# The order of VectorE's sums where the merge of a two-mixer encoder block begins

## What was changed

Only `dve_merge` and one wait in `pe_seven` are changed. At the beginning of each merge VectorE makes the weight sums S3 and S1 of pair 2 behind the gated products of `ua` 0, where merged tile 0 and T4 stood, S2 and T1 in between those of `ub` 1 and `ua` 1, and then T4, merged tile 0 and merged tile 1. T4 now comes last of the operand sums, so for pair 2 TensorE's P4 waits for it too.

```diff
--- before.py
+++ after.py
@@ -483,6 +483,8 @@
                 e.wait_ge(dve_sum.h, dve_sum.at((key, 'T1')))
             part('P5', Dd, s1_, X.T['T1'], True)
             e.wait_ge(dve_seven.h, dve_seven.at((key, 'u3')))
+            if prev is None and t1:
+                e.wait_ge(dve_sum.h, dve_sum.at((key, 'T4')))
             part('P4', C, a22, X.T['T4'], False)
             e.wait_ge(dve_seven.h, dve_seven.at((key, 'c22')))
             e.wait_ge(dve_sum.h, dve_sum.at((key, 'S4')))
@@ -1578,15 +1580,15 @@
             e.wait_ge(dve_sum.h, dve_sum.at((key, 'T3')))
             dve_t(e, key, X, 'T2', X.WT['T3'], X.W11, ALU.add)
             up('ua', 0)
-            merged(0)
-            e.wait_ge(dve_sum.h, dve_sum.at((key, 'T2')))
-            dve_t(e, key, X, 'T4', X.W21, X.WT['T2'], ALU.subtract)
+            for name in ('S3', 'S1'):
+                dve_s(e, key, ('ma', s, 2), ('mb', s, 2), X, name)
             up('ub', 1)
+            dve_s(e, key, ('ma', s, 2), ('mb', s, 2), X, 'S2')
             dve_t(e, key, X, 'T1', X.W12, X.W11, ALU.subtract)
             up('ua', 1)
+            dve_t(e, key, X, 'T4', X.W21, X.WT['T2'], ALU.subtract)
+            merged(0)
             merged(1)
-            for name in ('S3', 'S1', 'S2'):
-                dve_s(e, key, ('ma', s, 2), ('mb', s, 2), X, name)
             for fc in range(2, 16):
                 dve_gates7(e, s, fc)
                 if fc > 2:
```

## What the kernel has to compute

```python
proj = h @ w_in                                    # (B,T,IN_WIDTH), h is (8,2048,2048)
(..., ma, mb) = jnp.split(proj, ...)               # ma, mb: 2048 columns each
...
merged = jax.nn.sigmoid(ma) * (y_a @ w_up_a) + jax.nn.sigmoid(mb) * (y_b @ w_up_b)
return merged @ w_o                                # w_up_a, w_up_b: (1024, 2048)
```

## The kernel as it stood

| what | us |
|---|---|
| median of the two runs | 3909.3 |
| lowest and highest run | 3677.97 and 4140.62 |
| the profiled execution | 3683.44 |
| its span on the slowest core (core 4) | 3682.1 |
| spans of the eight cores | 3671.7 to 3682.1 |
| TensorE busy | 3527.2 (96%) |
| VectorE busy | 1778.8 (48%) |
| ScalarE busy | 961.3 (26%) |
| GpSimd busy | 374.5 (10%) |

### Its profile

One profiled execution on the slowest core, in us unless ns is written; L12 is line 12 of the kernel. 1 busy time (PEld: TensorE's weight loads), 2 busy tenths in 40 slices (PEclk: granted clock), 3 DMA queues, 4 the chain that ended last, 5 costly groups with the idle time before them and its releaser, 6 DMA issues.

```text
span 3682.1 us, 50544 instructions; the slowest of 8 cores (3671.7 to 3682.1 us)
## 1 busy us (share of the span) xinstructions
PE 3527.2 (96%) x17776; PEld 1633.8 (44%) x17776; DVE 1778.8 (48%) x2720; ACT 961.3 (26%) x1394; POOL 374.5 (10%) x712
## 2 busy tenths in 40 slices
PE   3699999999999999999999999999999999999995
PEld 1355544444444444444444444444444444444442
DVE  1254445554555353544555445555555536353543
ACT  2255545111141020200144545511114101010111
POOL 1111110111001011110110000011100010101010
PEclk8799999999999999999999999999999999999998
DMA  9966654656849556545496443344484464645543
GB/s 210 161 109 107 102 95 79 104 104 107 187 75 150 102 121 103 108 76 97 85 181 130 69 69 65 55 73 82 84 183 77 72 93 75 96 78 79 92 71 95
DMA packets 112993, 377.61 MB, mean 103 GB/s; under 512 B 12656, under 2 KB 13168, under 8 KB 111728
## 3 DMA queue, kind: packets, MB, share of 16 engines
q0 software_dynamic: 101952, 331.82, 52.7%
q1 hardware_dynamic: 10800, 42.57, 4.0%
HBM read 672.56 MB, written 16.78 MB: 187 GB/s over the span
## 4 chain that ended last, share of the span: by engine, by line
PE 92%; DMA 3%; DVE 2%; ACT 1%; issue 1%; another core or an unknown queue 0%; POOL 0%; DVEq 0%; ACTq 0%; POOLq 0%
PE PB L444 42%; PE PB L459 36%; PE PB L500 6%; DMA WR<-w_ada_l 3%; PE PB L773 3%; PE PB L506 1%; PE PB L582 1%; PE PB L515 1%; PE PB L525 0%; PE PB L623 0%; PE PB L929 0%; DVE R L1773 0%; PE PB L653 0%; PE PB L573 0%; PE PB L642 0%
## 5 line engine op out<-in xcount | busy, mean ns | idle before, releaser
L444 PE MATMUL PB<-R,WR 128*128 128x512 bf16 x7456 | 1658.7, 380 | 8.2 <-ACT R L960 4.6
L444 PEld LDWEIGHTS PB<-R,WR 128*128 128x128 bf16 x7456 | 722.2, 98 | 863.9 <-issue 24.4
L459 PE MATMUL PB<-R,WR 128*128 128x512 bf16 x3520 | 795.8, 379 | 0.0
L459 PE MATMUL PB<-R 128*128 128x512 bf16 x2640 | 607.1, 380 | 7.2 <-DVE R L1502 5.5
L459 PEld LDWEIGHTS PB<-R,WR 128*128 128x128 bf16 x3520 | 342.6, 98 | 417.2 <-issue 6.7
L459 PEld LDWEIGHTS PB<-R 128*128 128x128 bf16 x2640 | 258.3, 98 | 320.6 <-issue 10.7
L1764 DVE SCALAR_TENSOR_TENSOR R<-PB,CS,R 128x1024 f32<-128x1024 f32 x128 | 164.3, 1283 | 415.7 <-PE PB L444 415.7
L1150 ACT ACTIVATE R<-PB 128x512 f32<-128x512 f32 x110 | 65.5, 596 | 689.2 <-PE PB L459 689.1
L500 PE MATMUL PB<-R,WR 128*128 128x512 bf16 x1024 | 226.4, 379 | 6.0 <-DVE R L1564 3.2
L1507 DVE TENSOR_TENSOR R<-PB,R 128x512 f32<-128x512 f32 x110 | 76.0, 691 | 285.6 <-PE PB L459 280.8
L1843 POOL DMA_DIRECT2D WR<-w_in_l x173 | 91.4, 529 | 1050.5 <-PE PB L444 760.4
(11 more groups left out here) (137 smaller groups left out, 2648.1 us busy)
## 6 DMA issues: line engine op xcount, KB each, us to landing
WR<-w_fi_l POOLq DMA_DIRECT2D x176, 512.0 KB, 6.2
WR<-w_in_l POOLq DMA_DIRECT2D x173, 512.0 KB, 6.0
WR<-w_ada_l POOLq DMA_DIRECT2D x96, 512.0 KB, 15.8
WR<-w_fo_l POOLq DMA_DIRECT2D x128, 352.0 KB, 5.2
WR<-w_o_l POOLq DMA_DIRECT2D x32, 512.0 KB, 15.7
R<-xT SPq DMA_DIRECT2D x32, 512.0 KB, 31.7
WR<-xT POOLq DMA_DIRECT2D x32, 512.0 KB, 5.2
outT<-R SPq DMA_DIRECT2D x32, 512.0 KB, 14.6
```

The lines of the kernel that those rows point to most:

```text
L444: ins = e.matmul(out, w[:, kc * 128:(kc + 1) * 128], H(chunks[kc], hf), start=(kc == 0), stop=(kc == nk - 1))
L459: ins = e.matmul(out, lhs[:, k * 128:(k + 1) * 128], rhs(k), start=first and k == 0, stop=k == 7, skip_group_check=not first)
```

## A guess before measuring

TensorE, busy 96% of the span, was the bound, losing time to VectorE's queue order at merge starts. Gains of 4.24 + 4.33 us plus 1.37 for the clock, 9.94, gave 3671 us, the middle of two bases; range 3657 to 3690.

## Timing with the edit

About level: a run takes 0.27% less time than it did.

The changed kernel's median is 3673.91 us (28 runs), that of the kernel before, run beside it, 3684.63 us (27 runs). The ratio is 0.9973 with a 95% interval of 0.9961 to 0.9985: 9.9 us less, between 5.5 and 14.4. (Both kernels also have executions in which a die runs at a lower clock; the medians count them, the ratio leaves them out.) Of before's 27 executions 14 lie at 3677 to 3685 us, with a mean of 3679.9, and one at 3711.96; of the changed kernel's 28 executions 22 lie at 3666 to 3677 us, with a mean of 3672.1. These means are 7.8 us apart, and 9.9 with the one at 3711.96 counted in. So the kernel is faster, and the likely gain is 8 to 10 us. The profiled execution took 3674.85 us, its slowest core 3673.2 us; the eight cores' spans are 3662.0 to 3673.2 us, on average 3668.0 against 3675.9 before.

The account below looks back on a forecast made before the run.

Parts of the forecast that it names:

- Place of the gain: Merge starts: ua1 follows ub1 and P6 follows P1 without gaps; P6 4.24 us earlier in the first merge, 4.33 in the second.
- the rival that P6 waited for something else: First merge: TensorE's wait at 656.15 was for something else ending at the same time; then 3681 us; chance 0.03.
- The work moved back: VectorE's T4 and merged tiles, 4.8 us, fit behind S2 with no new wait, bounded at 0 to 1 us per merge.
- a part is given back at once: Rival: u3 or c22 late for P4 or P3, 1 us per merge, clock's gain lost; 3674 us; chance 0.17.
- The clock: P6 and P7, first merge, core 4: without the wait no clock fall is expected, gaining 1.37 us (bounds 0 to 1.37).
- signs of being wrong: Gap over 1 us before P4 or P3, longer pair 4 wait, new clock fall, or span within 3 us of the old.
- The wait at pair 4: TensorE's 1.72 us wait at 680.77, behind S3 of pair 4, stays and moves with P3 of pair 2.
- the gain of 4.24 us: First merge: P6 starts 4.24 us earlier, 1.34 from the wait before ua1 and 2.90 from that before P6.
- the second rival: Gain swallowed at pair 4's weights if shared memory sets their landing; only the second merge pays; 3676 us; chance 0.15.
- The sum: Both merges: 4.24 + 4.33 = 8.57 us, plus 1.37 for the clock on core 4, 9.94 in all.
- GpSimd's queue: T's beside GpSimd's load issues cost nothing; bound one T each, 0 to 2.3 us later landing.
- Slower by late weights: Rival: S3 and S1 wait for late weights ahead of ub1's products; 3697 us at the longest landing; chance 0.03.

Follow-up runs that it names:

- e1: Against the kernel before: merged tiles 0 and 1 go last, but T4 stays ahead of ub1's products and S3, S1, S2 behind ua1's; ratio 0.9982.
- e2: The changed kernel, but merged tile 0 and T4 stay ahead of ub1's products; four timed runs, 3678.28 to 4044.09 us, no ratio.
- e3: The changed kernel plus merged tile 1 made a second time on VectorE ahead of u2; one timed run, 3672.28 us, no ratio.
- e4: The changed kernel with modulation blocks 16 to 19 loaded and multiplied two parts at a time in pairs 4 to 7, not 2 and 3; ratio 0.9981.
- e6: The changed kernel with one modulation part in each of pairs 2 to 13 and two in pairs 14 and 15; ratio 0.9964.

## Review

### Why the prediction was right, and where it was off

- *Place of the gain.* ua1 behind ub1 and P6 behind P1, both without a gap: as forecast. P6 was to start at 651.91 on a core with ub0 at 635.82, 16.09 behind it; it is 16.09 or 16.10 on 14 of 16, and 16.31 on two, where the record of P6's first matmul is missing. e1 and e2 show the two halves: each wait was as long as the rows ahead of it in VectorE's queue, so the rival that P6 waited for something else falls too.
- *The work moved back.* It fitted, by as little as forecast: 0.53 us of room was forecast for c22 (0.2 to 0.4 after the signal), the trace shows 0.58, and e3 shows 0.34 to be usable. So the rival "a part is given back at once" did not come, and 0.34 us more would have begun it.
- *The clock.* The place was right: no fall at the changed kernel's 16 merge starts. The size was put at 1.37 us once, on core 4, because one profile was read. With two profiles half of all merge starts fell (16 of 32), and a fallen stage is 1.3 to 1.7 us longer: some 0.75 us per merge start and core, or 1.5 for both merges. That this is near 1.37 is luck. And one of the prediction's own signs of being wrong did show: a granted clock below 1 in a place that had none, at 676 us on core 4 of the changed kernel, behind the wait at pair 4. It took 3.4 us of full clock on that core. The prediction had no term for a fall there.
- *The wait at pair 4.* It was said to move with P3. It did on average, but not core by core: before, 0 to 3.2 us on the eight cores, 1.45 on average (second profile 0 to 2.9, 1.8); after, 0 to 3.4, 1.2 on average. On core 4 it is 3.03 us where the prediction's row has 1.72, another of its signs of being wrong, though the second profile of before differs from the first by as much (core 0: 2.87 and 0). So the gain of 4.24 us was not swallowed there, and the second rival falls. But the slowest core of the changed profile is the one with the longest such wait (3.4 us on core 3). e4 and e6 show that the issue hangs on the ring's slots, which the prediction had only argued; how long the landing then takes stays open.
- *The sum.* 9.94 us by rows, 9.9 measured, with an interval of 5.5 to 14.4. This is closer than the sum deserves: its clock term was one core's, the slowest core differs from profile to profile, and of the 9.9 measured about 2 hang on the one execution at 3711.96 us. Without it 7.8 are measured, nearer to the 8.57 of the two orders alone, and the mean span of the cores fell by 7.9. The stage itself, 4.2 to 4.3 us shorter per merge without falls, is the firm part. The absolute time was put at 3671 on a base of 3680.7, against means of 3672.1 and 3679.9: both near.
- *GpSimd's queue.* Its issues take 0.53 us as before; the one at 639.75 on core 3 lies within T2 (639.37 to 641.65) and takes no longer, so a T beside it cost nothing that the rows show. The Trainium skill (SBUF — State Buffer, "SBUF: two separate sides") has the two exclude each other in some forms; no run here shows it for these.
- *Slower by late weights.* Not tried: S3 of the first pair started without a wait in all profiles, so the issue 39 us ahead was early enough.

### What to carry to other kernels

Where a tuned kernel changes from one stage to the next, write out the rows of the engine that serves the busy one and give each a date by which it is needed: what nobody waits for goes last, even if it is "earlier" work. Then work out the first dates behind the moved rows, since the hole they go into has an end (here 0.34 us away). A wait of TensorE can cost more than its length, when the granted clock falls behind it; count this over all cores and more than one profile, and look for it behind the waits that a change leaves as well as behind those that it takes away.

### What the runs showed of the hardware that was not expected

- The clock falls behind some of the longer waits of TensorE, and single waits of little over 2 us are enough. At the merge starts 0.40 and 1.41 us never brought a fall (e1, 0 of 16); 0.40 and 2.37 did in 10 of 16, 1.17 or 1.27 and 2.74 in 16 of 32. At c22 none of 27 waits up to 1.98 us did, and 14 of 29 from 2.02 to 3.67 us. Each fall took some 1.7 us of full clock, two of those at c22 3.4 us. The Trainium skill (TensorE: Matmul & The Clock Gate, Part 1) has the gate follow recent activity, with a phase that varies from run to run; the traces agree, as the same program with the same waits fell on one core and not on its neighbour, and on core 1 in the second profile of before and not in the first.
- VectorE's wait for its own last result took 0.10 us behind S3 and 0.38 us behind a merged tile (e3), whose row is f32 to bf16. Whether the types make the difference was not tried.
- VectorE starts on the two tiles of 512 KB for pair 4, issued together, 7.6 to 11.5 us after their issue on the eight cores of the changed kernel (662.20 to 673.72 on core 3), where the median landing of all loads is 6.1. That they are issued together is not shown to be the reason: in e4 the later tile of pair 6, issued 3.46 us behind the other, took 8.5 to 11.8 us.
